# A hybrid decoder trunk on eight cores: the order of GpSimd's squares, and a gates unit with 16 matmuls

## The edit

Two things, independent of each other. GpSimd squares halves 4 and 5 (the third prefix block) before the own rows, where before it squared them after. And the weights of the gates unit, which fill 64 of the 128 columns of a tile, are laid a second time into the other 64; VectorE writes their low part into columns 64 to 127 of the high tile, so that two matmuls per feature tile, with the high and the low activation, give rows 0 to 63 with the high weights and rows 64 to 127 with the low weights; VectorE then adds the rows of the second kind to those of the first. The unit that next uses the bank waits for these additions.

```diff
@@ gpsimd
-            for j in range(4):
+            for j in range(6):
                 half_squares(j)
             pool.wait_ge(own_loaded, 16)
             for m in range(KT):
                 add_square(m, x[:, m, :], row_acc[:, 0:WH], WH)
             pool.wait_ge(acc_done, 1)
-            for j in range(4, 2 * NPRE + 2):
+            for j in range(6, 2 * NPRE + 2):
                 half_squares(j)
@@ tensor, gemm
                         evacuated(pe, before)
+                        if UNITS[before][0] == "gates":
+                            pe.wait_ge(gates_added, 2)
...
-                        mm = three(out, ((hi[i], a), (hi[i], b), (lo[i], a)), k == 0, k == end)
+                        if kind == "gates":
+                            pairs = ((hi[i], a), (hi[i], b))
+                        else:
+                            pairs = ((hi[i], a), (hi[i], b), (lo[i], a))
+                        mm = three(out, pairs, k == 0, k == end)
@@ vector
             def low(r):
                 i = split_at(r)
                 v.wait_ge(w_hi_done, i + 1)
+                if r == 0:
+
+                    raw, high = (t[:, s, :].rearrange("p (k c) -> p k c", k=KT)[:, :, 64:P] for t, s in ((w_raw, i % NR), (w_hi, 0)))
+                    v.tensor_tensor(high, raw, high.bitcast(F32), ALU.subtract).then_inc(w_lo_done, 1)
+                    return
                 v.tensor_tensor(w_lo[:, r % NS, :], w_raw[:, i % NR, :], w_hi[:, r % NS, :].bitcast(F32), ALU.subtract).then_inc(w_lo_done, 1)
...
             evacuated(v, AT["gates", 0])
+            low_part = gb[BANK[AT["gates", 0]]]
+            v.tensor_tensor(ig_row, low_part[64:64 + HEADS, 0:W], ig_row, ALU.add).then_inc(gates_added, 1)
+            v.tensor_tensor(f_row, low_part[96:96 + HEADS, 0:W], f_row, ALU.add).then_inc(gates_added, 1)
+            v.wait_ge(gates_added, 2)
             v.tensor_scalar(f_row, f_row, cst[0:HEADS, C_BF:C_BF + 1], None, ALU.add).then_inc(f_ready, 1)
@@ weights, on the host
     gate_w[:, 32:32 + HEADS] = wi[:, G0 + HEADS:G0 + 2 * HEADS]
+    gate_w[:, 64:P] = gate_w[:, 0:64]
```

More of the change, by code:

```diff
@@ L309, in trunk @@
         silu_done, hid_done, h_hi_done, h_lo_done, y_ready, stored = sems("silu_done hid_done h_hi_done h_lo_done y_ready stored")
-        fin_ready, = sems("fin_ready")
+        fin_ready, gates_added = sems("fin_ready gates_added")
         gained_done, last_sq, sel_ready, mrows_hi_done, mrows_lo_done = sems(
```

## The program it belongs to

```python
def rmsnorm(x, g):
    x32 = x.astype(jnp.float32)
    y = x32 * lax.rsqrt(jnp.mean(x32 * x32, axis=-1, keepdims=True) + EPS) * g.astype(jnp.float32)
    return y.astype(x.dtype)

def hybrid_mixer(xn, conv_state, C0, n0, m0, w_in, b_in, conv_w, g_mh, w_out, chunk):
    proj = xn @ w_in + b_in
    splits = np.cumsum([CONV_DIM] * 3 + [MLSTM_DIM] * 4).tolist()
    gb, gc, hc, q, k, v, o, gates = jnp.split(proj, splits, axis=-1)
    ...
    ig = gates[..., :MLSTM_HEADS].astype(f32)
    lf = jax.nn.log_sigmoid(gates[..., MLSTM_HEADS:].astype(f32))
    h, (C, n, m) = mlstm(qh, kh, vh, ig, lf, C0.astype(f32), n0.astype(f32), m0.astype(f32), chunk)
    ...

# per layer: mixer, memory cross-attention, SwiGLU, each after an rmsnorm, with residual adds
# D_MODEL 1024, 4 heads of 128, SEQ 2048, D_FF 2816
```

## The kernel as it stood

| | |
|---|---|
| time, three runs | 643.82 us median, 642.61 to 660.73 |
| profiled execution | 643.11 us, its span on the cores 635.1 to 640.0 us |
| TensorE (PE) busy | 620.4 us, 97% of the span, 4611 matmuls |
| VectorE (DVE), ScalarE (ACT), GpSimd (POOL) busy | 404.9, 263.0 and 231.2 us |
| DMA | 88.96 MB, mean 139 GB/s |
| mean granted TensorE clock of the cores | 0.986 to 0.994 |

### One profiled run, no edit

The page is one execution under the profiler, slowest core; times in us unless marked ns, Lnnn a source line. Parts: engine busy times, 40 slices in busy tenths (PEclk is TensorE's granted clock), DMA queues, the critical chain, the costliest instruction groups (busy, mean ns, idle before and its releaser), DMA issues.

```text
span 639.8 us, 11447 instructions; the slowest of 8 cores (635.1 to 640.0 us)
## 1 busy us (share of the span) xinstructions
PE 620.4 (97%) x4611; PEld 603.9 (94%) x4611; DVE 404.9 (63%) x703; ACT 263.0 (41%) x460; POOL 231.2 (36%) x223
## 2 busy tenths in 40 slices
PE   8899699999999999999999999999999999999994
PEld 7899699999999999999999997899999999999993
DVE  4976666568644408888878885576655555555551
ACT  4622230212303424545546554445545454553351
POOL 1679846445100000000027930055544443433440
PEclk9999799999999999999999999999999999999998
DMA  8862234202000402544569774266766666666632
GB/s 229 255 171 95 72 93 132 67 1 66 2 1 2 132 1 85 144 148 138 164 200 267 222 203 138 94 184 178 222 177 194 172 191 173 190 196 197 202 100 66
DMA packets 25507, 88.96 MB, mean 139 GB/s; under 512 B 3692, under 2 KB 4332, under 8 KB 24816
## 3 DMA queue, kind: packets, MB, share of 16 engines
q1 hardware_dynamic: 25024, 87.66, 46.2%
q10 hardware_dynamic: 432, 0.59, 0.3%
HBM read 84.54 MB, written 3.69 MB: 138 GB/s over the span
## 4 chain that ended last, share of the span: by engine, by line
PE 88%; POOL 3%; DMA 1%; DVE 0%; issue 0%; ACT 0%; DVEq 0%; SPq 0%; POOLq 0%
PE gb L558 61%; PE gb L570 6%; PE gb L571 6%; PE gb L572 6%; PE side L613 2%; DMA x<-x_own 1%; PE side L911 1%; PE side L558 1%; POOL r_tmp L488 1%; POOL sq L486 1%; POOL sq L467 1%; POOL sq L472 1%; PE side L589 0%; PE side L801 0%; POOL acc L474 0%
## 5 line engine op out<-in xcount | busy, mean ns | idle before, releaser
L1310 DVE TENSOR_TENSOR w_lo<-w_raw,w_hi 128x1024 fp32r<-128x1024 f32 x129 | 167.8, 1307 | 14.0 <-ACT w_hi L1002 13.6
L1002 ACT ACTIVATE w_hi<-w_raw 128x1024 fp32r<-128x1024 f32 x129 | 136.0, 1056 | 93.3 <-PE gb L558 89.0
L558 PE MATMUL gb<-xn_hi,w_hi 128*128 128x258 f32 (+1 forms) x584 | 166.4, 285 | 0.0
L558 PE MATMUL gb<-xn_hi,w_lo 128*128 128x258 f32 (+1 forms) x584 | 165.9, 284 | 0.0
L558 PE MATMUL gb<-xn_lo,w_hi 128*128 128x258 f32 (+1 forms) x584 | 164.3, 281 | 0.0
L558 PEld LDWEIGHTS gb<-xn_lo,w_hi 128*128 128x128 f32 x584 | 110.1, 189 | 0.1
L558 PEld LDWEIGHTS gb<-xn_hi,w_hi 128*128 128x128 f32 x584 | 109.8, 188 | 0.1
L558 PEld LDWEIGHTS gb<-xn_hi,w_lo 128*128 128x128 f32 x584 | 109.9, 188 | 0.0
L570 PE MATMUL gb<-wkv_hi,xp_hi 128*128 128x352 f32 (+1 forms) x308 | 102.7, 333 | 1.6 <-DVE wkv_lo L1319 1.6
L571 PE MATMUL gb<-wkv_hi,xp_lo 128*128 128x352 f32 (+1 forms) x308 | 99.1, 322 | 0.0
L572 PE MATMUL gb<-wkv_lo,xp_hi 128*128 128x352 f32 (+1 forms) x308 | 98.4, 319 | 0.0
(11 more groups left out here) (290 smaller groups left out, 1221.7 us busy)
## 6 DMA issues: line engine op xcount, KB each, us to landing
w_raw<-w_st SPq DMA_DIRECT2D x129, 512.0 KB, 3.6
x_raw<-x_pre SPq DMA_DIRECT2D x13, 512.0 KB, 5.2
w_raw<-w_kv SPq DMA_DIRECT2D x7, 512.0 KB, 8.3
x<-x_own SPq DMA_DIRECT2D x1, 1040.0 KB, 8.5
x_raw<-mem_x SPq DMA_DIRECT2D x2, 512.0 KB, 3.6
k_cache<-kc_d SPq DMA_DIRECT2D x1, 1024.0 KB, 8.5
v_cache<-vc_d SPq DMA_DIRECT2D x1, 1024.0 KB, 12.1
o_mk<-mem_k SPq DMA_DIRECT2D x1, 1024.0 KB, 9.3
```

Of the source, the lines that this page charges most:

```text
L558: mm = pe.matmul(out, a, b, start=first and i == 0, stop=last and i == len(pairs) - 1)
L1002: act.activation(w_hi[:, r % NS, :], w_raw[:, i % NR, :], ACT.Copy).then_inc(w_hi_done, 1)
L1310: v.tensor_tensor(w_lo[:, r % NS, :], w_raw[:, i % NR, :], w_hi[:, r % NS, :].bitcast(F32), ALU.subtract).then_inc(w_lo_done, 1)
```

## Timing with the edit

The edit saved 1.6% of the run time.

The changed kernel took 633.42 us (median of four runs, 632.83 to 660.81) against 643.81 us before. One run of each kernel, 660.81 us after and 660.73 before, fell in the slower state that the chip shows now and then whatever the kernel, and every ratio in this document leaves such runs out. The ratio is 0.9843, 95% interval 0.983 to 0.9857: 10.1 us less, 9.2 to 10.9. The profiled execution took 633.24 us, with a span of 631.4 us on its slowest core; all eight spans lie between 630.5 and 631.4 us, where before they lay between 635.1 and 640.0.

What follows compares the result with a forecast made beforehand. TensorE, busy 97% of the span, was taken to set the end. Wait and clock, 5.9 + 2.5 = 8.4 us, plus 0.9 for the gates gave 9.3: from 643.8 to 634.5, plus 0.5 for the tie: 635.0 us, range 632.8 to 638.8.

Steps and rivals of the forecast that it cites:

- The removed wait: Third block: TensorE's column sums of the squares no longer wait for GpSimd, 5.9 us off the path.
- The clock behind the wait: TensorE from 70 to 76 us, at mean granted clock 0.57 before, returns to full clock: 2.5 us gained.
- The gates unit: Gates unit loses 8 matmuls at 0.115 us each, 0.9 us off the path; VectorE's two additions counted as nothing.
- The own rows and the later blocks: GpSimd's own squares end near 66.6, row sum wanted after 87; the fourth block's squares come 3 us earlier.
- The near tie: Second block's outer product comes nearly together with VectorE's weights, 5 us after low parts ending near 66.8: 0.5 us added.
- The rival built on the tie: GpSimd traffic stretches VectorE's chain by 7 us, TensorE idles, clock falls, 8.4 us return; with gates' additions 645 us.

## Afterwards

### Why the prediction was right

The main cause of the 10.1 us is that TensorE no longer idles for GpSimd in the third block, and so no longer works at half clock behind that idle time. With the third block's squares moved ahead of the own rows and nothing else changed, the kernel took 634.5 us against 643.2, 8.4 us less (interval 7.4 to 9.5). The gates unit gives the rest.

- **The removed wait.** Before, TensorE waited 5.9 us for GpSimd's squares of the third block, which stood behind those of the core's own rows. The prediction took all of it off the path, because GpSimd would be done with the block at about 54.7 us, or 58 at the latest, and TensorE asks at 64.2. The squares were done at 54.1. The column sums of the third block, for which TensorE waits, start at 64.4 instead of 70.1, 5.7 us earlier. Right in mechanism and size.
- **The clock behind the wait.** The work behind the wait runs at a lower clock. That was put at 2.5 us, from the mean granted clock of 0.57 between 70 and 76 us. From the column sums to the outer product of the second block TensorE took 10.65 us before on the core that the 0.57 comes from, and 8.34 after: 2.3 us. Over the eight cores it was 9.95 to 11.59 us before and 8.33 to 8.34 after, so 1.6 to 3.3 us. The term was read on one core in the middle of that range; that it was so near the mark for the time of all eight is in part luck. That this is the clock was tested by putting 44 products nobody reads into the wait, with GpSimd's order as before. On three cores they covered the wait; on one of them the clock stayed at 1.00 and the same stretch took 8.32 us. On a core of the same execution where 2.2 us of idle time were left, the clock was 0.72 and it took 11.47 us. The mean of 0.57 is a mixture of the two levels, 1.2 and 2.4 GHz; on another core of the kernel before the mean is 0.50 for those six microseconds and 0.97 in the next six. On the core with 0.57, products of 336 columns start 0.28 us apart until 75.0 us and 0.15 us apart from 75.3 us. The Trainium skill, page "TensorE: Matmul & The Clock Gate", section "Part 1: The HAM clock gate", says the same: two states, full and half rate, set by how busy the array has been recently. This trace agrees: the two spacings stand nearly two to one, and nothing lies between them for longer than one product.
- **The gates unit.** Eight products of 258 columns were counted at 0.115 us each, 0.9 us. The stretch that holds the unit became 0.98 us shorter, 0.12 us each. VectorE's additions were counted as nothing. They take 0.42 and 0.43 us, and TensorE has no wait behind them. With the gates unit changed and GpSimd's order left as it was, the kernel took 641.7 us against 643.2, ratio 0.9982 (interval 0.9973 to 0.9992).
- **The own rows and the later blocks.** The own squares were forecast to end near 66.6, long before the row sum. They end at 67.0 and the row sum runs at 87.2, with no wait.
- **The near tie.** The outer product of the second block was expected close to VectorE's weights, at a cost of 0.5 us. This term was wrong: the product begins at 72.8 us and waits for nothing, because VectorE had the weights at 70.7, 2 us ahead. The low parts ended at 66.4, close to the 66.8 of the forecast, but the weights then took 4.4 us in place of 5. A wait of 0.3 us for VectorE appeared one block earlier, at the outer product of the first block, on all eight cores; the prediction had not counted it. The rival built on the tie, a new long wait with a new fall of the clock, did not come about.

The forecast time of 635.0 us was a saving of 9.3 us less 0.5 for the tie, so 8.8; measured are 10.1 (9.2 to 10.9). The profiled cores give 5.7 + 2.3 + 1.0 = 9.0 us. The 1.1 us that are left go with the choice of the profiled execution. The longest span of the profiled execution before was 640.0 us. Over 19 other executions of that kernel it was 640.0 to 643.7 us, 641.4 in the mean; over three of the kernel after it was 631.4 in the mean. That is 10.0 us, in line with the 10.1: the profiled execution before was a short one. In which stretch the others took longer is not shown; of that kernel only the profiled execution has a trace.

What the prediction did not count is that the time is that of the slowest of eight cores, and that before the change the cores were unequal. Wait and clock together cost 8.2 us on the core where the prediction read them (5.9 and 2.3), 8.7 on the worst (5.9 and 2.8) and 5.9 on the best (4.3 and 1.6). The end of the wait hung on a transfer: with the old order GpSimd stood idle until the own rows landed, and began on them at 43.74 us on the best core and 46.37 on the worst. On each of the eight cores TensorE's column sums start 23.8 or 23.9 us after that moment.

Core 4, the fastest of the kernel before, GpSimd as it begins on the own rows:

```profile
43.74 0.62 POOL L483 TENSOR_TENSOR r_tmp<-x 128x260 f32<-128x260 f32 x1 [1.56 <-DMA x<-x_own]
```

The spans of that execution and the mean clocks:

```profile
core 2: 640.0 us, clock 0.991
...
core 4: 635.1 us, clock 0.994
```

Core 4 got its own rows 2.5 us before core 2, the slowest. It waited 4.3 us for the squares instead of 5.9, and ended 4.9 us earlier: its column sums start 2.6 us earlier, the clock behind them costs it 0.7 us less, and 1.6 us lie behind the last outer product, some 160 us later. After the change GpSimd goes over to the own rows without any idle time, nothing on TensorE's path waits for that transfer, and the eight spans differ by 0.9 us.

Left open: the profiled executions differ by 9.9 us in time and by 8.6 us in span. In the profiled execution before, the time stood 3.1 us above the longest span, in the 19 others 1.8 to 2.5 us; why is not known. The landing of the own rows was not changed by itself; its part is read from the spread of the cores.

### What to carry to other kernels

Price an idle time of TensorE with the stretch behind it. Here 5.9 us of wait cost 8.4. With only half of the third block's squares moved ahead of the own rows, 2.1 to 3.4 us of wait were left, and only 3.7 us of those 8.4 came back, since the clock still fell on seven of eight cores. When a helper engine works strictly in program order, compare when each product is asked for: work wanted at 64 us stood behind work wanted at 87 us, and behind a transfer that landed at a different time on each core. On eight cores the time is that of the unluckiest one: read such a wait on every core before you price it, as here wait and clock cost 5.9 us on one core and 8.7 on another.

### What the runs showed of the hardware

- How much clock a short wait costs is not set by its length. In the kernel with half of the third block's squares moved ahead, the same wait of 2.58 us cost one core 0.1 us and another 3.1 us in one execution (8.45 and 11.47 us from the column sums to the outer product, a stretch that takes 8.34 without a wait). In the kernel with 44 unread products put into the wait, waits of 1.09, 1.65 and 1.66 us on three cores went with a mean clock of 0.86 from 71 to 83 us, and another wait of 1.66 us on a fourth core with 1.00. All of this was behind idle time of TensorE; without any, the stretch took 8.31 to 8.34 us on every core. The page "TensorE: Matmul & The Clock Gate" of the Trainium skill, Part 1, calls the number of slow matmuls variable from run to run of one kernel; here it varies between cores of one execution too.
- From 212 to 600 us all eight cores ran dense matmuls at a mean granted clock of 1.00, before and after the change. The page "TensorE: Matmul & The Clock Gate" of the Trainium skill, section "Seeing it yourself", describes a limit of 13/16 once three cores of a die do that. The rows of these two executions don't show it, and the measurement decides here.
- On VectorE, four low parts of an activation (128 x 256 each) took 3.46 to 3.67 us on the eight cores before and 2.86 or 2.87 us after, at the same place, with GpSimd busy beside them in both. It goes with GpSimd's order: 2.86 or 2.87 us with the order alone changed, 3.46 to 3.67 with the gates unit alone changed. In the old order GpSimd squares 128 x 512 pieces of the third block there, in the new one 128 x 260 pieces of the own rows. Why that makes a difference was not looked into.
